# The convolution norm's two means: VectorE sums eight tiles, TensorE multiplies one, and gate pieces and levels run in another order

## The chip, the cores and the metric

The kernel runs on one core of a Trainium2 chip. The metric is the device time of one execution in microseconds (us), as the median of repeated runs; lower is better. TensorE is the matrix engine, VectorE (DVE in the rows) and ScalarE (ACT) are the elementwise engines, GpSimd (POOL) and SyncE (SP) mostly issue transfers here. Every engine runs its own list of instructions in order, and the engines meet only at semaphores.

## The reference, cut to what matters

The kernel computes two transformer blocks over 256 tokens of 1024 channels. The change lies in the second block, where the output of a causal depthwise convolution is layer-normed, beside a chunked linear recurrence and two sets of gates:

```
u = rms_norm_2(h, norm1_g[l]) * (1 + sc1) + sh1
zq, zf, zi, zg, zca, zcb, zga, zgb = jnp.split(u @ w_in[l], IN_SPLITS_2, axis=-1)
o = hgrn2_chunkwise(...)                       # the recurrence
y_a = (rms_norm_2(o) * silu(zg)) @ w_a[l]
glu = zca * sigmoid(zcb)
cv = causal_depthwise_conv(glu, conv_w[l], conv_b[l])    # 31 taps
cv = silu(layer_norm(cv, conv_ln_g[l], conv_ln_b[l]))    # mean and variance over 1024 channels
y_b = cv @ w_b[l]
merged = sigmoid(zga) * y_a + sigmoid(zgb) * y_b
h = h + g1 * (merged @ w_out[l])
h = h + g2 * peer_layer(...)                   # top-k over 16384 experts, rows gathered by index
```

The layer norm needs two means for each token: that of `cv` over 1024 channels, and that of the squared difference from it.

## The kernel before, in words

Activations lie channel by token: a tensor of 1024 channels and 256 tokens is eight column tiles of 128 partitions (channels) by 256 tokens, `[P, KT, SEQ]` with `KT = 8`. In the fast memory of a partition the eight tiles lie behind each other, so the same token of the next tile is 256 floats (1,024 bytes) further on.

A mean over channels therefore runs over partitions and over the eight tiles. TensorE does both at once: for each tile it multiplies by the constant `mean_d` (a 128x128 matrix filled with 1/1024) and accumulates the eight products in one bank of the accumulator memory, `ps[:, LN_BANK]`. Every partition then holds the mean. A full-precision matmul of 128x256 shows as two records in the trace, so eight tiles show as 16.

The stage around it is written out by hand, in one order for each engine. TensorE interleaves three kinds of work: `gate_piece(p)` for 12 weight pieces of the gates (two halves e of eight matmuls each, L2481 to L2491, with `L2489` the matmul), `level(n)` for the eight levels of the recurrence (L2493 to L2511, with `L2505` and, for the last level, `L2509`), and the two means (`L2536` and `L2542`). Then come the products of the recurrence (`L2555` to `L2557`), the dense products `w_b`, `w_a`, `w_out`, and the peer layer.

VectorE prepares each level with `level_in(n)` (L1658, L1659, L1661) and takes each level's result out with `level_out(n)` (L1673, for the last L1676), and between them it runs the convolution (`conv`, L1619) and the norm: subtract the mean (L1700), reciprocal of the root (L1704), multiply (L1706), later the low part `cv_lo` (L1712). `level(n)` waits for `level_in(n)` and for earlier `level_out`s; `level_in(n)` waits for `level(n-1)`.

ScalarE takes each half of a gate piece out of the accumulator with `gate_copy(i)` (L1070), squares the centred values into `sq2` (L1099), takes the root (L1103), the activation (L1106) and the high part (L1109). Half `i` of the gates waits for `gate_copy(i-3)`, because three accumulator banks take turns.

SyncE loads one weight piece of 1 MB for each ring slot that a piece releases (`L639`, four slots), and behind each load it issues copies that build `pairs`, the table of expert rows (L652, L653). The peer layer's gathers on GpSimd (L808) begin once all of `pairs` is written and the first experts are chosen.

Of the kernel before, what the change touches and what calls it, by code (L numbers as in the profile page):

```python
# [25 lines left out]
AX_X = mybir.AxisListType.X  # L26
# [3 lines left out]
KT = D // P  # L30
SEQ = 256
# [14 lines left out]
CONV_K = 31  # L46
# [141 lines left out]
def program(nc, a, out):  # L188
    ctx = ExitStack()
    with ctx:  # L190
# [3 lines left out]
        def sem(name):  # L194
            return ctx.enter_context(nc.semaphore(name))
# [3 lines left out]
        ps = ctx.enter_context(nc.psum_tensor("ps", [P, 8, 512], F32))  # L199
# [25 lines left out]
        def place(at=None):  # L225
            if at is not None:
                spot[0] = at

        def view(*shape):
            n = int(np.prod(shape))  # L230
            assert spot[0] + n <= ARENA, (spot[0], n)
            v = arena[:, spot[0]:spot[0] + n]
            spot[0] += n
            names = "abcd"[:len(shape)]
            if len(shape) == 1:
                return v
            return v.rearrange(f"p ({' '.join(names)}) -> p {' '.join(names)}",
                               **dict(zip(names, shape)))
# [7 lines left out]
        def C(name):  # L246
            at, n = CON[name]
            return con[:, at:at + n]
# [69 lines left out]
        z = view(4, KT, SEQ)  # L318
# [4 lines left out]
        o_h_at = spot[0]  # L323
        o_h = view(KT, SEQ)
        fade = z[:, 2]
        key = z[:, 1]
        place(zi_at)
        zraw_hi, zraw_hi_f = parts("zraw_hi", KT, SEQ + 2)
# [11 lines left out]
        sq2 = view(KT, SEQ)  # L340
# [158 lines left out]
        conv_step = sem("conv_step")  # L499
        ln_mm = sem("ln_mm")  # L500
        ln_act = sem("ln_act")
        lev_mm = sem("lev_mm")
        lev_in = sem("lev_in")
        lev_out = sem("lev_out")
# [51 lines left out]
        LN_BANK = 7  # L556
# [16 lines left out]
        def head_tile(n):  # L573
            return n // 4 * 2 + n % 2, n // 2 % TT
# [240 lines left out]
        def _(act):  # L815
# [192 lines left out]
            for n in range(units):  # L1008
                hd, t = head_tile(n)
# [54 lines left out]
            def gate_copy(i):  # L1064

                if i % 2:
                    act.wait_ge(used, BASE["z_gate"] + i // 2 + 1)
                else:
                    act.wait_ge(z_mm, i // 2 + 1)
                act.activation(gates[:, i // KT, i % KT, :], ps[:, GATE_BANKS[i % 3], 0:SEQ], GATES[i // KT]).then_inc(z_ev, 1)  # L1070
# [19 lines left out]
            for t in range(TT):  # L1090
                for half in range(2):
                    act.activation(zi[:, t, half * 512:(half + 1) * 512], ps[:, t * 2 + half, :], ACT.Copy
                                   ).then_inc(zi_ev, 1)
            for i in range(16):
                gate_copy(i)

            act.wait_ge(cv_step, 1)
            act.wait_ge(diag_mm, 1)
            act.activation(sq2[:, :, :], z[:, 0], ACT.Square).then_inc(ln_act, 1)  # L1099
            for i in range(16, 18):  # L1100
                gate_copy(i)
            act.wait_ge(ln_mm, 2)
            act.activation(rstd[:, 0:SEQ], ps[:, LN_BANK, 0:SEQ], ACT.Sqrt, bias=eps[:, :]).then_inc(ln_act, 1)  # L1103
# [3 lines left out]
                               ).then_inc(ln_act, 1)  # L1107
            act.wait_ge(ln_act, 2 + KT)
            act.activation(cv_hi[:, :, :], z[:, 0], ACT.Copy).then_inc(cv_hi_done, 1)  # L1109
            for i in range(18, 3 * KT):  # L1110
                gate_copy(i)
            def late(n):

# [163 lines left out]
        def _(dve):  # L1277
# [319 lines left out]
            cv = z[:, 0]  # L1597
            TAPS = 2 * (CONV_K - 1)
# [32 lines left out]
            def blocks(x, b, e):  # L1631

                v = x.rearrange("p h t -> p (h t)").rearrange("p (n e b) -> p n e b", e=2, b=b)
                return v[:, :, e, :]
# [13 lines left out]
            def level_in(n):  # L1648

                if n == 0:  # L1650
                    dve.tensor_tensor(q_run, q, fade, ALU.mult).then_inc(lev_in, 1)
                    return
                b = LEVELS[n - 1]
                dve.wait_ge(lev_mm, n)
                dve.wait_ge(lev_in, 2 * n - 1)
                if n >= 2:
                    dve.wait_ge(lev_up, n - 1)
                dve.tensor_tensor(blocks(q_run, b, 1), blocks(q_run, b, 1), spread(b, 0), ALU.mult).then_inc(lev_in, 1)  # L1658
                dve.tensor_tensor(blocks(key, b, 0), blocks(key, b, 0), spread(b, 1), ALU.mult).then_inc(lev_in, 1)  # L1659
                if 2 * b < P:  # L1660
                    dve.tensor_tensor(block_fade[2 * b], faded(b, 0), faded(b, 1), ALU.mult).then_inc(lev_up, 1)  # L1661

            def level_out(n):

                b = LEVELS[n]
                dve.wait_ge(lev_mm, n + 1)
                dve.wait_ge(lev_out, n + 1)
                src = ps[:, LEVEL_BANKS[n % 2]:LEVEL_BANKS[n % 2] + 2, :].rearrange("p k t -> p (k t)")
                if b < P:
                    m = masks[:, n * P:(n + 1) * P].rearrange("p (n b) -> p n b", b=b)  # L1670
                    per = P // b
                    dst = AT[:, :, 0:2, :].rearrange("p h c t -> p h (c t)").rearrange("p h (n e b) -> p h n e b", e=2, b=b)
                    dve.copy_predicated(dst[:, :, :, 1, :], m[:, None, :, :].broadcast_to([P, HEADS, per, b]),  # L1673
                                        src.rearrange("p (h n b) -> p h n b", h=HEADS, b=b)).then_inc(lev_out, 1)
                else:
                    dve.tensor_copy(AT[:, :, 2, :], src.rearrange("p (h t) -> p h t", t=P)).then_inc(lev_out, 1)  # L1676
# [14 lines left out]
            for n in range(1, 4):  # L1691
                level_in(n)
                level_out(n - 1)
                conv(33 if n < 3 else KT // 2 * TAPS)

            level_in(4)
            level_out(3)
            dve.wait_ge(ln_mm, 1)
# [1 line left out]
            dve.tensor_tensor(cv, cv, mean, ALU.subtract).then_inc(cv_step, 1)  # L1700
            level_in(5)
            level_out(4)
            dve.wait_ge(ln_act, 2)
            dve.reciprocal(rstd[:, 0:SEQ], rstd[:, 0:SEQ]).then_inc(cv_step, 1)  # L1704
            dve.wait_ge(cv_step, 2)
# [373 lines left out]
        def _(pe):  # L2079
# [21 lines left out]
            def blk(slot, b):  # L2101
                return ring[:, slot, b * P:(b + 1) * P]
# [117 lines left out]
            for p in range(6):  # L2220
                piece = BASE["w_in"] + p
                for e in range(2):
                    i = 2 * p + e
# [21 lines left out]
            for p in range(2):  # L2245
                piece = BASE["w_in"] + 6 + p
                for e in range(2):
                    half = piece % 2 * 2 + e
                    parts_ready(0, piece, e)
                    for b in range(2):  # L2250
                        k = p * 4 + e * 2 + b
                        wide = slice(b * 512, (b + 1) * 512)
                        for t, (at, n) in enumerate(token_tiles(0, 3)):
                            pe.matmul(ps[0:n, t, :], u_hi[:, k, at:at + n], w_hi[:, half, wide], start=(k == 0), stop=False)
                            pe.matmul(ps[0:n, t, :], u_lo[:, k, at:at + n], w_hi[:, half, wide], start=False, stop=False)
                            mm = pe.matmul(ps[0:n, t, :], u_hi[:, k, at:at + n], w_lo[:, half, wide], start=False, stop=(k == KT - 1))
# [5 lines left out]
            for kind, tiles in ((0, token_tiles(X0, 2)), (1, token_tiles(0, 3))):  # L2262
                for s, (at, n) in enumerate(tiles):
                    for j in range(4):
                        col = 16 * kind + s * 8 + j * 2
                        mm = pe.matmul(ps[0:n, 6, col:col + WIDE].rearrange("p (d e) -> p d e", e=2), sq[:, 4 * kind + j, at:at + n],
                                       two, start=True, stop=True)
# [4 lines left out]
            for b in range(4):  # L2272
                for i in range(2):
                    hd = 2 * b + i
                    for k in range(2):
                        mm = pe.matmul(ps[0:QK, HEAD_BANKS[b], i * SEQ:(i + 1) * SEQ], wuq[:, k, hd * QK:(hd + 1) * QK],
                                       cqn[:, k, :], start=(k == 0), stop=(k == 1))
# [59 lines left out]
            for s, (at, n) in enumerate(token_tiles(0, 3)):  # L2337
                if s:
                    key_rotated(1 + s)
                for hd in range(HEADS):  # L2340
                    col = 16 + s * 8 + hd
                    mm = pe.matmul(ps[0:n, 6, col:col + WIDE], ksq[0:QK, hd, at:at + n], one, start=True, stop=True)
# [14 lines left out]
            for t, (at, n) in enumerate(token_tiles(0, 3)):  # L2357
                mm = pe.matmul(ps[0:n, t, :], ckvn[:, at:at + n], wuv, start=True, stop=True)
# [72 lines left out]
            for p in range(4):  # L2431
# [3 lines left out]
                for e in range(2):  # L2435
                    m = 2 * p + e
                    for b in range(KT):
                        mm = pe.matmul(ps[:, m, 0:SEQ], blk(slot, e * KT + b), oT[:, b, 0:SEQ], start=(b == 0), stop=(b == KT - 1))
# [24 lines left out]
            for p in range(4):  # L2463
                piece = BASE["zi"] + p
                slot = piece % RING
                for e in range(2):
                    half = slot % 2 * 2 + e
                    parts_ready(1, piece, e)
                    for b in range(2):
                        k = p % 2 * 4 + 2 * e + b  # L2470
                        block = slice(b * 512, (b + 1) * 512)
                        for t in range(TT):
# [4 lines left out]
                            mm = pe.matmul(dst, u_lo[:, k, c], w_hi[:, half, block], start=False, stop=(k == KT - 1))  # L2477
                    mm.then_inc(half_used, 1)


            def gate_piece(p):  # L2481
                piece = BASE["z_gate"] + p
                slot = piece % RING
                pe.wait_ge(landed[slot], piece // RING * 16 + 16)
                for e in range(2):
                    i = 2 * p + e
                    pe.wait_ge(z_ev, 4 * KT + max(i - 2, 0))
                    for b in range(KT):
                        mm = pe.matmul(ps[:, GATE_BANKS[i % 3], 0:SEQ], blk(slot, e * KT + b), u[:, b, 0:SEQ],  # L2489
                                       start=(b == 0), stop=(b == KT - 1))  # L2490
                    mm.then_inc(used if e else z_mm, 1)  # L2491
# [25 lines left out]
            for hd in range(HEADS):  # L2517
                for t in range(TT):
                    mm = pe.matmul(ps[:, 1, hd * TT + t:hd * TT + t + WIDE], qk[:, hd, t * P:(t + 1) * P], C("ones")[:, 0:WIDE],
                                   start=True, stop=True)  # L2520
# [9 lines left out]
                gate_piece(2 + 2 * n)  # L2530
            level(3)
            gate_piece(7)

            for m in range(KT):
                pe.wait_ge(conv_step, (m // 2 + 1) * (2 * CONV_K) - 1 + m % 2)
                mm = pe.matmul(ps[:, LN_BANK, 0:SEQ], C("mean_d"), z[:, 0, m, :], start=(m == 0), stop=(m == KT - 1))  # L2536
            mm.then_inc(ln_mm, 1)
            level(4)
            gate_piece(8)
            pe.wait_ge(ln_act, 1)  # L2540
            for m in range(KT):
                mm = pe.matmul(ps[:, LN_BANK, 0:SEQ], C("mean_d"), sq2[:, m, :], start=(m == 0), stop=(m == KT - 1))  # L2542
            mm.then_inc(ln_mm, 1)
            level(5)
            gate_piece(9)
            level(6)
            gate_piece(10)
            level(7)
            gate_piece(11)

            pe.wait_ge(lev_out, len(LEVELS) + 1)
            for hd in range(HEADS):
# [4 lines left out]
                mm = pe.matmul(ps[:, hd // 2, at + P:at + 2 * P], zi[:, 1, c], AT[:, hd, 1, :], start=False, stop=True)  # L2557
# [305 lines left out]
```

## Time and profile before

| | |
|---|---|
| median of 3 runs | 1583.53 us (1583.47 to 1585.16) |
| the profiled execution's own time | 1581.72 us |
| its span, first to last instruction | 1579.8 us |
| mean granted TensorE clock | 0.981 |
| TensorE matmul busy | 1459.6 us (92%) |
| VectorE busy | 1042.9 us (66%) |
| ScalarE busy | 545.8 us (35%) |
| GpSimd busy | 571.0 us (36%) |

The span is the part of the execution that the trace shows; the profiled execution took 1.9 us more than its span. Busy shares are averages over stages with different limits, so that the stage of the change is read by itself.

### The profile page before, as it was taken

The page shows a single profiled execution, that of the slowest core. Times are in us where ns is not written, and L with a number is a line of the kernel's source. Part 1 is how long each engine was busy: PE and PEld are TensorE (multiplying, and loading weights), DVE is VectorE, ACT ScalarE, POOL GpSimd, SP SyncE. Part 2 cuts the span into 40 slices and gives each one's busy share as a digit, 9 for nine tenths or more (in the row PEclk, how much of TensorE's full clock was granted, in tenths as well). Part 3 has the DMA queues.
Part 4 walks back from the last instruction along what each step waited for, and adds up shares of the span by engine and source line. Part 5 has one row for each costly group of instructions (what it writes and reads, how often), then busy time and mean ns, then how long its engine had stood idle before and what let it go on. Part 6 is the DMA issues. An engine that isn't in the chain of part 4 may idle for free.

```text
span 1579.8 us, 22800 instructions
## 1 busy us (share of the span) xinstructions
PE 1459.6 (92%) x8300; PEld 1121.9 (71%) x8300; DVE 1042.9 (66%) x2168; ACT 545.8 (35%) x1128; POOL 571.0 (36%) x382
## 2 busy tenths in 40 slices
PE   8999999999999999999999999898988888788777
PEld 7999997767899999999999985444444443233333
DVE  6655376875743328998954567785858585858556
ACT  6444353463544436442134242221212121212113
POOL 2455338220344441001002225455555445544442
PEclk9999999999999999999999999999999999989999
DMA  9888959996999997999956959999999999999996
GB/s 365 315 327 316 350 212 345 313 325 239 401 382 366 382 372 290 381 398 337 366 213 245 406 213 363 427 426 426 426 427 427 427 426 427 427 427 427 427 427 281
DMA packets 99814, 571.91 MB, mean 362 GB/s; under 512 B 11536, under 2 KB 11664, under 8 KB 50448
## 3 DMA queue, kind: packets, MB, share of 16 engines
q1 hardware_dynamic: 61056, 298.15, 50.8%
q0 software_dynamic: 37520, 268.47, 40.5%
q10 hardware_dynamic: 1152, 4.16, 0.7%
q8 instruction: 52, 0.85, 0.2%
q14 instruction: 34, 0.28, 0.0%
HBM read 569.67 MB, written 135.27 MB: 446 GB/s over the span
## 4 chain that ended last, share of the span: by engine, by line
PE 59%; DMA 24%; DVE 5%; SPq 5%; POOL 3%; issue 2%; ACT 1%; ACTq 0%; POOLq 0%; DVEq 0%
DMA arena<-pairs,eidx 18%; PE ps L2717 12%; PE ps L2098 8%; PE ps L2097 8%; PE ps L2096 8%; PE ps L2489 5%; DMA ring<-pairs,eidx 3%; SPq L653 3%; PE ps L2185 2%; PE ps L2183 2%; PE ps L2184 2%; SPq L652 2%; POOL w_lo L743 2%; DMA arena<-in_ada 2%; PE ps L2608 2%
## 5 line engine op out<-in xcount | busy, mean ns | idle before, releaser
L2717 PE MATMUL ps<-arena 128*128 128x512 f32 x912 | 429.9, 625 | 84.9 <-ACT arena L1238 83.6
L2717 PEld LDWEIGHTS ps<-arena 128*128 128x128 f32 x912 | 177.4, 199 | 322.7 <-issue 206.2
L1950 DVE CUSTOM_DVE_ANT_0 arena<-arena 128x1024 f32<-128x1024 f32 x228 | 275.4, 1224 | 158.1 <-DMA arena<-pairs,eidx 158.0
L808 POOL DMA_INDIRECT arena<-pairs,eidx x227 | 273.3, 1204 | 285.7 <-PE ps L2717 247.2
L743 POOL TENSOR_TENSOR w_lo<-ring,w_hi 128x1024 fp32r<-128x1024 f32 x76 | 208.1, 2740 | 257.3 <-DVE w_lo L1291 173.4
L2096 PE MATMUL ps<-u_hi,w_hi 128*128 128x256 f32 (+1 forms) x912 | 259.3, 284 | 1.8 <-POOL w_lo L743 1.5
L2098 PE MATMUL ps<-u_hi,w_lo 128*128 128x256 f32 (+1 forms) x912 | 259.5, 285 | 0.0
L2097 PE MATMUL ps<-u_lo,w_hi 128*128 128x256 f32 (+1 forms) x912 | 259.2, 284 | 0.0
L828 ACT ACTIVATE w_hi<-ring 128x1024 fp32r<-128x1024 f32 x188 | 197.8, 1056 | 149.3 <-PE ps L2185 71.2
L2096 PEld LDWEIGHTS ps<-u_hi,w_hi 128*128 128x128 f32 x912 | 172.1, 189 | 3.2 <-issue 2.5
L2098 PEld LDWEIGHTS ps<-u_hi,w_lo 128*128 128x128 f32 x912 | 172.3, 189 | 0.0
L2097 PEld LDWEIGHTS ps<-u_lo,w_hi 128*128 128x128 f32 x912 | 171.5, 188 | 0.0
L1291 DVE TENSOR_TENSOR w_lo<-ring,w_hi 128x1024 fp32r<-128x1024 f32 x71 | 89.5, 1260 | 80.8 <-ACT w_hi L828 80.8
L1232 ACT ACTIVATE arena<-arena 128x4 f32<-128x4 f32 (+1 forms) x73 | 15.0, 206 | 351.6 <-DVE arena L1950 351.6
L1238 ACT ACTIVATE arena<-con,arena 128x128 f32<-128x128 f32 x256 | 82.8, 391 | 124.2 <-DVE arena L1974 121.3
L1619 DVE SCALAR_TENSOR_TENSOR arena<-arena,cols 128x256 f32<-128x256 f32 x240 | 98.2, 476 | 0.0
L2185 PE MATMUL ps<-glu_hi,w_lo 128*128 (+2 forms) x320 | 91.0, 284 | 0.0
L2183 PE MATMUL ps<-glu_hi,w_hi 128*128 (+2 forms) x320 | 90.8, 284 | 0.0
L2184 PE MATMUL ps<-glu_lo,w_hi 128*128 (+2 forms) x320 | 90.8, 284 | 0.0
L1374 DVE TENSOR_TENSOR arena<-arena,ps 128x272 f32<-128x272 f32 (+1 forms) x44 | 18.9, 430 | 108.3 <-PE ps L2098 105.6
L1357 DVE SCALAR_TENSOR_TENSOR arena<-arena,silu_c 128x1536 f32<-128x1536 f32 x32 | 67.2, 2105 | 27.0 <-DMA arena<-in_ada 27.0
L2489 PE MATMUL ps<-u,ring 128*128 128x256 f32 x384 | 84.7, 380 | 0.0
(388 smaller groups left out, 2409.7 us busy)
## 6 DMA issues: line engine op xcount, KB each, us to landing
ring<-in_stream SPq DMA_DIRECT2D x121, 1024.0 KB, 7.4
pairs<-in_peer_u SPq DMA_DIRECT2D x128, 512.0 KB, 7.6
pairs<-in_peer_v SPq DMA_DIRECT2D x128, 512.0 KB, 9.1
arena<-in_ada SPq DMA_DIRECT2D x32, 768.0 KB, 6.6
arena<-in_stream SPq DMA_DIRECT2D x8, 1024.0 KB, 9.8
arena<-pairs,eidx POOLq DMA_INDIRECT x227, 17.8
h<-in_x_t SPq DMA_DIRECT2D x2, 544.0 KB, 4.9
ring<-in_stream SPq DMA_DIRECT2D x2, 512.0 KB, 6.8
```

The source lines that it names most:

```text
L743: pool.tensor_tensor(lo[:, half, :], ring[:, slot, e * HALF:(e + 1) * HALF], hi[:, half, :], ALU.subtract).then_inc(used if e else lo_done, 1)
L808: pool.indirect_dma_start(slot_of(n), None, pairs, own).then_inc(landing(n)[0], 16)
L828: act.activation(w_parts(k)[0][:, half, :], ring[:, slot, e * HALF:(e + 1) * HALF], ACT.Copy).then_inc(hi_done, 1)
L1950: dve.tensor_tensor_reduce(row, row, hf[:, n % HEAD_ROWS // TOPK, :], 1.0, 0.0, ALU.mult, ALU.add, dots[:, n % HEAD_ROWS:n % HEAD_ROWS + 1 ...
L2096: pe.matmul(dst, hi[:, half, block], x[0][:, b, 0:w], start=(b == 0), stop=False)
L2097: pe.matmul(dst, hi[:, half, block], x[1][:, b, 0:w], start=False, stop=False)
L2098: mm = pe.matmul(dst, lo[:, half, block], x[0][:, b, 0:w], start=False, stop=(b == KT - 1))
L2183: pe.matmul(ps[:, m, 0:w], w_hi[:, half, block], hi, start=first, stop=False)
L2184: pe.matmul(ps[:, m, 0:w], w_hi[:, half, block], lo, start=False, stop=False)
L2185: mm = pe.matmul(ps[:, m, 0:w], w_lo[:, half, block], hi, start=False, stop=False)
L2489: mm = pe.matmul(ps[:, GATE_BANKS[i % 3], 0:SEQ], blk(slot, e * KT + b), u[:, b, 0:SEQ], start=(b == 0), stop=(b == KT - 1))
L2717: mm = pe.matmul(ps[:, Y_BANKS[j // TOPK] + half, :], diag[:, n % DIAGS, :], slot_of(n)[:, D + half * 512:D + half * 512 + 512], start=(hd ...
```

## The change

VectorE gets two new instructions, `reduce_sum` over the tile axis: one adds the eight tiles of `cv`, right behind the convolution, the other the eight tiles of `sq2`, behind `level_out(4)`. Each writes one tile of 128x256 into `tile_sum`, which lies in the place of `z[:, 3]` (free by then). TensorE multiplies that one tile by `mean_d` for each mean, in place of eight. A new semaphore `ln_sum` tells TensorE that a sum is there.

TensorE's order changes with it: `gate_piece(8)` now stands ahead of the first mean, pieces 9 and 10 ahead of the second mean and of level 6, and piece 11 is split, one half ahead of level 7 and one behind it. ScalarE's `gate_copy` calls move by two to match: 18 of them ahead of the square and 20 ahead of the root, in place of 16 and 18.

```
+        tile_sum = z[:, 3, 0:2, :]
+        ln_sum = sem("ln_sum")
 # ScalarE
-            for i in range(16):
+            for i in range(18):
                 gate_copy(i)
             act.wait_ge(cv_step, 1)
             act.wait_ge(diag_mm, 1)
             act.activation(sq2[:, :, :], z[:, 0], ACT.Square).then_inc(ln_act, 1)
-            for i in range(16, 18):
+            for i in range(18, 20):
                 gate_copy(i)
             act.wait_ge(ln_mm, 2)
...
-            for i in range(18, 3 * KT):
+            for i in range(20, 3 * KT):
                 gate_copy(i)
 # VectorE
+            dve.wait_ge(conv_step, KT // 2 * (TAPS + 2))
+            dve.reduce_sum(tile_sum[:, 0, :], cv.rearrange("p k t -> p t k"), AX_X).then_inc(ln_sum, 1)
             level_in(4)
             level_out(3)
             dve.wait_ge(ln_mm, 1)
...
             level_in(5)
             level_out(4)
+            dve.wait_ge(ln_act, 1)
+            dve.reduce_sum(tile_sum[:, 1, :], sq2.rearrange("p k t -> p t k"), AX_X).then_inc(ln_sum, 1)
             dve.wait_ge(ln_act, 2)
 # TensorE
-            def gate_piece(p):
+            def gate_piece(p, halves=range(2)):
-                for e in range(2):
+                for e in halves:
...
             level(3)
             gate_piece(7)
-            for m in range(KT):
-                pe.wait_ge(conv_step, (m // 2 + 1) * (2 * CONV_K) - 1 + m % 2)
-                mm = pe.matmul(ps[:, LN_BANK, 0:SEQ], C("mean_d"), z[:, 0, m, :], start=(m == 0), stop=(m == KT - 1))
-            mm.then_inc(ln_mm, 1)
+            gate_piece(8)
+            pe.wait_ge(ln_sum, 1)
+            pe.matmul(ps[:, LN_BANK, 0:SEQ], C("mean_d"), tile_sum[:, 0, :], start=True, stop=True).then_inc(ln_mm, 1)
             level(4)
-            gate_piece(8)
-            pe.wait_ge(ln_act, 1)
-            for m in range(KT):
-                mm = pe.matmul(ps[:, LN_BANK, 0:SEQ], C("mean_d"), sq2[:, m, :], start=(m == 0), stop=(m == KT - 1))
-            mm.then_inc(ln_mm, 1)
+            gate_piece(9)
+            pe.wait_ge(ln_sum, 2)
+            pe.matmul(ps[:, LN_BANK, 0:SEQ], C("mean_d"), tile_sum[:, 1, :], start=True, stop=True).then_inc(ln_mm, 1)
             level(5)
-            gate_piece(9)
+            gate_piece(10)
             level(6)
-            gate_piece(10)
+            gate_piece(11, [0])
             level(7)
-            gate_piece(11)
+            gate_piece(11, [1])
```

## Rows read from the trace of the kernel before

**Rows 1.** The page's busy times by engine, and its chain that ended last.

```profile
PE 1459.6 (92%) x8300; PEld 1121.9 (71%) x8300; DVE 1042.9 (66%) x2168; ACT 545.8 (35%) x1128; POOL 571.0 (36%) x382
...
PE 59%; DMA 24%; DVE 5%; SPq 5%; POOL 3%; issue 2%; ACT 1%; ACTq 0%; POOLq 0%; DVEq 0%
```

**Rows 2.** Stretches: length, busy us (instructions) by engine, clock, DMA share, GB/s.

```profile
780.00:800.00 20.00, 20.00 (x125) 18.47 (x124) 17.67 (x33) 3.06 (x4) 0.00 (x0) 1.00 1.00 366
800.00:820.00 20.00, 20.00 (x115) 18.14 (x113) 9.60 (x9) 10.42 (x15) 0.00 (x0) 1.00 0.35 133
...
1200.00:1400.00 200.00, 164.31 (x406) 75.95 (x405) 138.64 (x346) 41.05 (x116) 98.98 (x82) 0.96 1.01 427
```

**Rows 3.** The chain that ended last, 783 to 840: start, length, what.

```profile
784.33 6.96 PE ps L2489 x32
791.29 3.45 PE ps L2536 x16
794.75 3.52 PE ps L2505 x32
798.26 6.96 PE ps L2489 x32
805.23 3.45 PE ps L2542 x16
...
829.64 1.78 PE ps L2509 x16
...
838.33 0.22 PE ps L2555 x2
```

**Rows 4.** VectorE in order of time: start, duration, line, [idle before <-releaser].

```profile
776.51 13.53 DVE L1619 SCALAR_TENSOR_TENSOR arena<-arena,cols 128x256 f32<-128x256 f32 x34
...
794.78 2.29 DVE L1700 TENSOR_TENSOR arena<-arena,ps 128x2048 f32<-128x2048 f32 x1 [1.10 <-PE ps L2536]
798.30 1.23 DVE L1658 TENSOR_TENSOR arena<-arena 128x1024 f32<-128x1024 f32 x1 [1.23 <-PE ps L2505]
...
800.71 1.26 DVE L1673 COPY_PREDICATED arena<-masks,ps 128x1024 f32<-128x1024 uint32 x1
809.22 1.75 DVE L1704 RECIPROCAL rstd<-rstd 128x256 f32<-128x256 f32 x1 [7.25 <-ACT rstd L1103]
...
831.46 1.22 DVE L1676 COPY arena<-ps 128x1024 f32<-128x1024 f32 x1 [3.00 <-PE ps L2509]
```

**Rows 5.** VectorE's groups by shape: the reduce of this size class, mean ns last.

```profile
L1886 DVE TENSOR_REDUCE arena<-arena 128x32 f32<-128x512 f32 x14 | 9.6, 686 | 0.5
```

**Rows 6.** VectorE in order of time: a level_in(1) multiply, masked copies of level 0 and level 2.

```profile
735.27 1.21 DVE L1658 TENSOR_TENSOR arena<-arena 128x1024 f32<-128x1024 f32 x1
...
738.68 2.44 DVE L1673 COPY_PREDICATED arena<-masks,ps 128x1024 f32<-128x1024 uint32 x1
...
775.37 1.24 DVE L1673 COPY_PREDICATED arena<-masks,ps 128x1024 f32<-128x1024 uint32 x1
```

**Rows 7.** ScalarE in order of time: square, last copy, table load, root.

```profile
797.11 1.91 ACT L1099 ACTIVATE arena<-arena 128x2048 f32<-128x2048 f32 x1 [5.39 <-DVE arena L1700]
...
805.26 0.38 ACT L1070 ACTIVATE arena<-ps 128x256 f32<-128x256 f32 x1 [3.07 <-PE ps L2489]
805.66 1.28 ACT L1103 ACT_TABLE_LOAD   x1
808.72 0.47 ACT L1103 ACTIVATE rstd<-ps,eps 128x256 f32<-128x256 f32 x1 [1.77 <-PE ps L2542]
```

**Rows 8.** SyncE in order of time: the first and last of four loads, of gate pieces 8 to 11.

```profile
763.62 0.34 SPq L639 DMA_DIRECT2D ring<-in_stream  x1
...
791.32 0.34 SPq L639 DMA_DIRECT2D ring<-in_stream  x1
```

**Rows 9.** The ring loads of L639, 700 to 960: issue to landing.

```profile
DMA to landing us min/median/max: 4.8/6.4/16.5
```

**Rows 10.** GpSimd in order of time, 700 to 860: its next work after 720.

```profile
841.19 2.42 POOL L743 TENSOR_TENSOR late_lo<-ring,late_hi 128x1024 fp32r<-128x1024 f32 x1 [120.33 <-DVE late_lo L1721]
```

## The prediction

> **What bounds the kernel now.** I read the page's busy times and chain first. TensorE is busy 92% of the span and holds 59% of the chain that ended last; transfers hold 24%, VectorE 5% [rows 1]. Shares over a span mix stages, so I read stretches next. From 780 to 820 us TensorE is busy without a gap at a granted clock of 1.00 (the 2.4 GHz level), while VectorE is busy 17.67 and then 9.60 of 20 us [rows 2]. From 1200 to 1400 us the picture is another: transfers use the whole of the DMA engines at 427 GB/s [rows 2], the gathers of the peer layer. That stage has a fixed amount to move, so whatever is saved ahead of it should move it forward as it is.
>
> Then the chain inside the change's stage. It is TensorE alone, piece behind piece: gate piece 7, the first mean, level 4, gate piece 8, the second mean, and on to gate piece 11 and the recurrence's products at 838.33 [rows 3]. So in this stage TensorE's own work sets the end, and work taken off it is worth its length until another engine is late. Who could be late is VectorE, and its rows carry the rest of the argument [rows 4].
>
> **What is removed.** Each mean occupies the chain for 3.45 us in 16 records, two for each of eight tiles [rows 3]. One tile in place of eight leaves 3.45 / 8 = 0.43 us. Two means save 2 x (3.45 - 0.43) = 6.04 us of TensorE.
>
> **What is moved on TensorE.** No gate matmul and no level is added or dropped: a gate piece stays 6.96 us, a level 3.52, the last 1.78 [rows 3], and splitting piece 11 makes two halves of 3.48. I write the new order from 784.33 on. Gate pieces 7 and 8 end at 798.25. First mean to 798.68, level 4 to 802.20, piece 9 to 809.16, second mean to 809.59, level 5 to 813.11, piece 10 to 820.07, level 6 to 823.59, half of piece 11 to 827.07, level 7 to 828.85, the other half to 832.33, against 838.33: 6.0 us. That holds if nobody is waited for, which is now checked wait by wait.
>
> **The price of a reduce.** The trace of before has no reduce that steps over tiles. Its input is 2048 floats in a partition, each 1,024 bytes from the next one read. From below: a reduce of 512 floats that lie together takes 0.686 us [rows 5], and 1536 more at the rate of the 2048-element subtract, 2.29 us / 2048 = 1.12 ns [rows 4], make 2.4 us. From above: the only instruction here whose price hangs on how its elements lie is the masked copy, 2.44 us at level 0, where it writes every other float, and 1.24 us at level 2, where it writes four together [rows 6]. That is 1.97 times, and 2.4 x 1.97 = 4.7 us. Neither row is this operation: the first has its kind and not its pattern, the second a broken pattern and another kind. A read without any neighbours is nearer to the broken pattern, so I take 4.7 us and keep 2.4 for the range. Other engines don't slow it: GpSimd has nothing to do until 841.19 [rows 10].
>
> The Trainium skill speaks against the change here: Advanced Engine Details and Errata (section SBUF Cachelines) says that the fast memory works in lines of 16 bytes, and that an access which finds a new line each time pays a penalty. No run shows that for a reduce yet; by that rule the reduce is above 2.4 us, and the saving is short of the full 6.0.
>
> **First reduce.** The convolution ends at 776.51 + 13.53 = 790.04 [rows 4]. With 0.05 us for its wait on the last tap, the reduce ends at 794.8 (at 2.4 us: 792.5). TensorE wants it at 798.25 only, because piece 8 stands in between: 3.4 us to spare. Queued behind the reduce on VectorE are level_in(4) and level_out(3). Their like, level_in(5) and level_out(4), ran from 798.30 to 800.71 + 1.26 = 801.97 [rows 4], 3.67 us. So they end at 798.5, before the mean at 798.68: the subtract starts 0.04 us behind the mean, as it did (794.75, 794.78) [rows 3, 4], and ends at 801.0. The square takes 1.91 us [rows 7] and ends at 803.0; ScalarE's copies up to half 17 are done when it starts, as piece 8 ended at 798.25.
>
> **Second reduce.** level_in(5) waits for level 4 (802.20), so with level_out(4) VectorE is busy to 802.24 + 3.67 = 805.9. The square is done by then. The reduce runs to 805.9 + 4.7 = 810.6, and TensorE, through with piece 9 at 809.16, waits 1.5 us. This is the one new stall. At 2.4 us the sum is ready at 808.3 and nothing stalls. In general the stall is the reduce's price less 3.2 us.
>
> **What comes behind it.** With the stall TensorE's second mean ends at 811.1. ScalarE now copies piece 9 (halves 18 and 19) ahead of the root; its last copy comes 0.2 us behind 809.16, then the table load of 1.28 us [rows 7] is through at 810.8, so the root still waits for the mean. Root 0.47 [rows 7], reciprocal 1.75 and multiply about 2.29 [rows 4] put VectorE at 815.8; level_in(6) and level_out(5) take it to 819.5. Level 6 wants level_in(6) at 821.6: covered by the 6.96 us of piece 10. level_in(7) starts when level 6 ends at 825.1 and takes 2.4 us; level 7 wants it behind the half piece, 3.48 us later: 1.1 us to spare. Were the half piece not there, this would cost 2.4 us. level_out(6), cv_lo and level_out(7) then cost 1.3, 2.3 and 1.22 us [rows 4] from 827.5, to 832.4; the recurrence's products want level_out(7) at 833.8. So 1.4 us is the thinnest cover at the end. Halves 20 to 23 of the gates find their accumulator banks free, since ScalarE is through with the activation and high part near 823.
>
> **Transfers.** A released slot starts the next load and two copies into `pairs`. Pieces 8, 9 and 10 release their slots 7 to 10 us earlier, so three loads of `w_b` move forward; the fourth follows piece 11 and moves with it. The loads that the gates need are issued at 763.62 to 791.32 [rows 8] and land after at most 16.5 us [rows 9]: piece 8 by 780.1 for a want at 791.3, piece 11 by 807.8 for a want at 825. The engines have room for what moves forward (share 0.35 from 800 to 820) [rows 2]. I cost this at nothing. Without that room a load would be late for the first `w_b` product, more than 25 us behind its issue.
>
> **Sum.** 6.04 - 1.5 = 4.5 us less at the recurrence's products, and the same at the end. The profiled execution took 1581.72 us (span 1579.8 and 1.9 around it), so it would take 1577.2. The median of the runs stands 1.8 above the profiled one: 1583.53 - 4.5 = 1579.0 us.
>
> **The rivals.** *Full rate:* the reduce doesn't mind the distance, 2.4 us each, no stall: 1583.53 - 6.0 = 1577.5. For it: the reduce reads one input in order, and the multiply of level_in(1), which reads and writes every other float too, takes 1.21 us for 1024 elements [rows 6], where level_in(5), with 16 together, takes 1.23 [rows 4]. Against: they still find two floats next to one another within 16 bytes, and the reduce finds none. The Trainium skill, VectorE: DVE Perf Modes (section on the perf-mode tier table), gives a two-input operation of 2048 floats 2293 ns, which the trace's subtract agrees with (2289 ns), and puts a reduce at the same one-element rate; by that alone the time is this rival's.
>
> *The reduce becomes the bound (slower):* above about 6.1 us the first reduce holds level_in(4) beyond 798.68 and so level 4, and both stalls grow together. Level 4 starts (price - 6.1) late, the second mean about 3 us plus as much again. They eat the 6.04 at about 7.7 us each; at four times 2.4 = 9.6 us the result is some 4 us slower, 1587.5. For it: no row bounds a read at this distance. Against: it needs over three times the contiguous rate, and the worst ratio here is 1.97.
>
> *Nothing arrives:* the gathers wait for the last write into `pairs` or a late weight load, and the gain is spent there: 1583.5. Against: the last load of this stage moves with TensorE, and the DMA engines have room between 800 and 820.
>
> **How the numbers follow.** Forecast 0.52, full rate 0.31, the reduce as the bound 0.07, nothing or under 3 us arriving 0.10. What a measurement of this kernel can tell from no change is about 0.2%, 3.2 us. The forecast (4.5) and full rate (6.0) are faster by more: 0.82 with 0.01 lost to noise; the last case is mostly no change: 0.11; slower 0.07. The range runs from full rate less 1 us of scatter (the three runs spread 1.7) to 2.5 us above the forecast, where a dearer reduce or a gain partly lost would land: 1576.5 to 1581.5.
>
> **What would show it.** Two reduces near 790 and 806 us, by their length 2.4, 4.7 or more; a wait of TensorE ahead of the second mean only, as long as the reduce's price less 3.2; two matmul records for each mean; the recurrence's products at 833.8 (832.3 at full rate); and the same interval from there to the end. The prediction is wrong if level 4, level 6, level 7 or the recurrence's products wait for VectorE, or if the interval behind 838 grows.

## The result and the profile after

The changed kernel took 1574.61 us (median of 6 runs, 1571.06 to 1576.82) against 1583.50 us (6 runs, 1582.66 to 1585.16): ratio 0.9944, 95% interval 0.9932 to 0.9955. That is 8.9 us, where 4.5 were forecast, and below the forecast range. The profiled execution shows less: its span is 1574.1 us, 5.7 under that of before. So the result has two questions: did the stage do what the steps said, and where are the other 3 us?

The chain that ended last in the changed kernel, from gate piece 7 to the recurrence's products (start, length, what), answers to [rows 3].

```profile
783.38 13.87 PE ps L2495 x64
797.24 0.43 PE ps L2541 x2
797.67 3.53 PE ps L2511 x32
801.21 0.02 issue
801.23 0.04 DVE arena L1660
801.27 1.10 issue
802.37 1.22 DVE arena L1661
...
804.90 3.57 DVE arena L1708
808.51 0.70 PE ps L2545 x2
809.21 3.52 PE ps L2511 x32
812.73 6.96 PE ps L2495 x32
819.69 3.52 PE ps L2511 x32
823.21 3.51 PE ps L2495 x16
826.72 1.78 PE ps L2515 x16
828.50 3.46 PE ps L2495 x16
831.96 0.22 PE ps L2557 x2
```

The two means are two records each, pieces 7 and 8 are one stretch, and piece 11 is two halves. From 783.38 to 831.96 are 48.58 us, against 54.00 in [rows 3]: 5.42 less. The chain leaves TensorE in one place, ahead of the second mean (L2545), where it passes over VectorE's level_in(5) and second reduce (L1708); the 1.10 us of `issue` lie within VectorE's work there and are no wait of TensorE. TensorE's own rows in order of time (start, duration, idle before) give the length of that wait.

```profile
801.03 7.12 PE L2495 MATMUL ps<-u,ring 128*128 128x256 f32 x32
808.51 0.70 PE L2545 MATMUL ps<-arena,con 128*128 128x256 f32 x2 [0.36 <-DVE arena L1708]
```

It is 0.36 us, and the mean behind it takes 0.27 more of the chain than the first mean (0.70 against 0.43): 0.63 in all. That is 6.05 - 5.42, where 6.05 us is what the stage gains with no wait in it (the additions below). VectorE's rows answer to [rows 4] and show the price that no row of before had.

```profile
789.12 3.69 DVE L1699 TENSOR_REDUCE arena<-arena 128x256 f32<-128x2048 f32 x1
...
797.71 2.29 DVE L1704 TENSOR_TENSOR arena<-arena,ps 128x2048 f32<-128x2048 f32 x1 [1.27 <-PE ps L2541]
...
803.64 1.25 DVE L1675 COPY_PREDICATED arena<-masks,ps 128x1024 f32<-128x1024 uint32 x1
804.80 3.66 DVE L1708 TENSOR_REDUCE arena<-arena 128x256 f32<-128x2048 f32 x1
...
828.91 1.22 DVE L1678 COPY arena<-ps 128x1024 f32<-128x1024 f32 x1
```

A reduce takes 3.7 us: between the two bounds (2.4 and 4.7), nearer to the middle than to either bound. The last copy (L1678, level_out(7)) ends at 830.1, 1.8 us before the recurrence's products want it. ScalarE's rows answer to [rows 7].

```profile
808.19 0.39 ACT L1072 ACTIVATE arena<-ps 128x256 f32<-128x256 f32 x1 [3.07 <-PE ps L2495]
808.60 1.28 ACT L1105 ACT_TABLE_LOAD   x1
809.89 0.47 ACT L1105 ACTIVATE rstd<-ps,eps 128x256 f32<-128x256 f32 x1
```

The two moved copies delay the table load, and the root now starts behind it without idling: the load ends at 809.88 and the mean at 809.21, where the prediction had the mean last. Nothing on TensorE noticed, since a whole gate piece lies ahead of level 6.

So the stage gave 5.4 us. Behind the products both kernels run the same instructions and took 741.6 us before and 742.3 after. Ahead of the stage they run the same instructions too, and took 1.0 us less in the changed kernel's execution. The other 3 us are not in this pair of traces.

### The profile page after: what moved, and what is told of

Its sections match the earlier page's. It is cut to its first block, busy times and chain, and to the rows that moved or that the text cites. A ratio compares the mean times of both kernels' runs of the same rounds, so it can differ in the third digit from the quotient of the medians.

```text
span 1574.1 us, 22747 instructions
## 1 busy us (share of the span) xinstructions
PE 1456.4 (93%) x8272; PEld 1117.5 (71%) x8272; DVE 1048.2 (67%) x2170; ACT 545.8 (35%) x1128; POOL 565.5 (36%) x382
## 4 chain that ended last, share of the span: by engine, by line
PE 58%; DMA 24%; DVE 6%; SPq 5%; POOL 3%; issue 2%; ACT 1%; ACTq 0%; POOLq 0%; DVEq 0%
DMA arena<-pairs,eidx 15%; PE ps L2719 12%; PE ps L2104 8%; PE ps L2103 8%; PE ps L2102 8%; DMA ring<-pairs,eidx 6%; PE ps L2495 5%; SPq L655 3%; PE ps L2191 2%; PE ps L2189 2%; PE ps L2190 2%; SPq L654 2%; DMA arena<-in_ada 2%; POOL w_lo L745 2%; PE ps L2511 2%
## 5 line engine op out<-in xcount | busy, mean ns | idle before, releaser
L810 POOL DMA_INDIRECT arena<-pairs,eidx x227 | 269.9, 1189 | 289.9 <-PE ps L2719 250.6
```

What stands on the lines that cost most here:

```text
L810: pool.indirect_dma_start(slot_of(n), None, pairs, own).then_inc(landing(n)[0], 16)
```

## The experiments

Two theories of the surplus. **A**: only the stage differs; two long stretches with the same instructions, one ahead of it and one behind, scatter by several us, and the two medians caught them differently. **B**: the changed program gains some 3 us outside the stage as well.

**The changed kernel again**, on three more occasions, and **the kernel before as if it were another**, no edit in either.

> The changed kernel as it is, once more. Its profile showed the stage from 783 us to the recurrence's products 5.4 us shorter, and the stretch behind the products no shorter (742.1 against 741.5 us), while its median was 8.9 us lower. Theory A (only the stage counts, the other 3.5 us is scatter between executions): 5 to 6 us below the kernel before this time, and the stretches ahead of 783 and behind the products scatter by a few us from profile to profile. Theory B (the other 3.5 us belongs to the changed program): 8 to 10 us below again.

> The changed kernel a third time, with no edit. Theory A: stage 48.6 us against 54.0, 5.4 us below before, by 4 to 7 in the medians. Theory B: 8 to 9 us below, as in the two comparisons so far (8.9 and 8.2), with stretches outside the stage that are shorter in the profile too.

> The changed kernel once more with no edit, on another occasion, since its three comparisons gave 8.9, 8.2 and 6.3 us for a stage that is 5.4 us shorter in each profile. Theory A (two stretches with the same instructions scatter by 5 and 3 us): the comparison lies between 4 and 8 us, and the mean over all four comes nearer to 5.4. Theory B (the changed program gains about 3 us outside the stage): 8 us or more.

> The kernel before, unchanged, timed as if it were another kernel: how far a comparison can stand off zero with no cause. In the six profiles so far the stretch ahead of the gate pieces ran 779.5 to 784.3 us and that behind the recurrence's products 740.7 to 742.4 us, with the same instructions. Theory A (scatter of those two stretches): within 2 us of before, and its stage from gate piece 7 to the products 54.0 us. Theory B (a changed program is faster outside the stage): also 0, so that the changed kernel's surplus would have to come back in the next run.

Measured: 1573.21 us against 1581.42 (ratio 0.9947, interval 0.9932 to 0.9962), 1574.79 against 1581.05 (0.9964, 0.9951 to 0.9977), 1575.37 against 1581.53 (0.9968, 0.9950 to 0.9985). The kernel before against itself: 1580.93 against 1581.05 (0.9997, 0.9987 to 1.0007). On the four occasions the medians differ by 8.9, 8.2, 6.3 and 6.2 us, so the surplus over 5.4 doesn't come back as a constant. The intervals of the first two (7.1 to 10.8 and 6.0 to 10.8 us) leave 5.4 out, those of the later two (3.6 to 7.7 and 2.4 to 7.9) hold it.

**The order alone**: the new order of pieces and levels, eight tiles multiplied, no sums.

```
-            dve.wait_ge(conv_step, KT // 2 * (TAPS + 2))
-            dve.reduce_sum(tile_sum[:, 0, :], ...)
...
-            pe.matmul(ps[:, LN_BANK, 0:SEQ], C("mean_d"), tile_sum[:, 0, :], start=True, stop=True).then_inc(ln_mm, 1)
+            for m in range(KT):      # as before
+                ...
```

> The new order of gate pieces and levels, but TensorE multiplies all eight tiles for both means, and there are no sums on VectorE. Theory A: TensorE's work is that of before and no wait opens, so the products start where they did, within 0.5 us of 55 us behind the start of gate piece 7 (54.0 before), and the time is that of before within 2 us. Theory B with the order as the cause (loads of w_b and copies into the pairs table move forward, the stage behind gains): 3 to 4 us below before though the products start no earlier.

Measured: 1581.44 us against 1581.42 (1.0008, 0.9996 to 1.0020), the stage to 0.01 us that of before. The loads that move forward neither gain nor cost anything that these runs can tell; B with the order as its cause is out.

**The sums alone**: sums and one tile, old order.

```
             level(3)
             gate_piece(7)
-            for m in range(KT): ...
+            pe.wait_ge(ln_sum, 1)
+            pe.matmul(ps[:, LN_BANK, 0:SEQ], C("mean_d"), tile_sum[:, 0, :], start=True, stop=True).then_inc(ln_mm, 1)
             level(4)
             gate_piece(8)
```

> The sums on VectorE and one tile for each mean, in the old order of gate pieces and levels. The reduces took 3.7 us in the changed kernel. In the old order nothing covers the first: it ends about 2.5 us behind gate piece 7, and level 4 then waits for level_in(4) as well, so that TensorE loses 4.4 us there and 0.7 to 1 ahead of the second mean. By my steps the products start about 1 us earlier than before in the stage. Theory A: about 1 us faster than before, hardly to be told from it. Theory B with the dropped instructions as the cause: 4 to 5 us faster.

Measured: 1584.60 us against 1581.42 (1.0017, 1.0003 to 1.0030), the stage 4.24 us longer than before. My expectation missed by 5 us. The waits ahead of the first mean and of level 4 came where it put them; the one ahead of the second mean did not come. TensorE in order of time:

```profile
781.65 7.13 PE L2495 MATMUL ps<-u,ring 128*128 128x256 f32 x32
791.24 0.82 PE L2541 MATMUL ps<-arena,con 128*128 128x256 f32 x2 [2.47 <-DVE arena L1699]
793.51 7.09 PE L2511 MATMUL ps<-arena 128*128 128x64 f32 x32 [1.45 <-DVE arena L1661]
800.39 9.57 PE L2495 MATMUL ps<-u,ring 128*128 128x256 f32 x32
```

and the stretches of the same execution (the third column from the right is the granted clock):

```profile
780.00:787.50 7.50, 7.50 (x44) 6.83 (x43) 7.50 (x20) 0.38 (x1) 0.00 (x0) 1.00 1.02 379
787.50:793.50 6.00, 2.10 (x8) 1.07 (x7) 5.97 (x5) 0.38 (x1) 0.00 (x0) 0.85 0.93 326
793.50:800.40 6.90, 6.89 (x33) 6.89 (x33) 3.48 (x3) 1.91 (x1) 0.00 (x0) 0.50 0.77 312
800.40:809.80 9.40, 9.40 (x33) 7.88 (x34) 7.21 (x5) 0.39 (x1) 0.00 (x0) 0.74 0.00 0
```

The waits for the reduce and for level_in(4) are 2.47 and 1.45 us. Behind them level 4 takes 7.09 us where it takes 3.68 with the clock at 1.00, and the gate piece 9.57 where it takes 7.13: the granted clock fell to 0.50, the 1.2 GHz level, after two idle stretches with one short mean between them. Behind 3.9 us of waiting came 5.9 us more in slow work. So the order is not an ornament of the change: in the old order, without piece 8 between piece 7 and the first mean, the sums lose.

**One tile and no sums**: TensorE multiplies the first tile alone and leaves out the other seven, which is the most that the change can give.

```
-            pe.wait_ge(ln_sum, 1)
-            pe.matmul(ps[:, LN_BANK, 0:SEQ], C("mean_d"), tile_sum[:, 0, :], start=True, stop=True).then_inc(ln_mm, 1)
+            pe.wait_ge(conv_step, KT // 2 * (2 * CONV_K))
+            pe.matmul(ps[:, LN_BANK, 0:SEQ], C("mean_d"), z[:, 0, 0, :], start=True, stop=True).then_inc(ln_mm, 1)
```

> The new order with no sums at all: TensorE multiplies the first tile alone for both means, so that the norm's mean and variance are those of one tile in eight. It shows the most that the change can give if the sums cost nothing. Both theories: the stage 6.0 us shorter than before, with no wait ahead of the second mean. Theory A: 6 us below before in time, and within 1 us of the changed kernel. Theory B: 9 to 10 us below before.

Measured: 1573.87 us against 1581.42 (0.9948, 0.9935 to 0.9961); the stage 6.04 us shorter than before. The second mean starts without a wait:

```profile
808.70 0.59 PE L2541 MATMUL ps<-arena,con 128*128 128x256 f32 x2
```

The term 6.04 of the sum is right to a hundredth.

**More work on TensorE in the kernel before**: does a shift of the stage's end reach the end one for one?

```
+            for turn in range(2):
                 for m in range(KT):
                     mm = pe.matmul(ps[:, LN_BANK, 0:SEQ], C("mean_d"), sq2[:, m, :], start=(m == 0), stop=(m == KT - 1))
```

> The kernel before, with the second mean multiplied twice over (16 tiles' products in place of 8; the second pass restarts the sum, so the result is the same). TensorE has 3.45 us more work on the path and no engine anything else. It tests whether a shift of the stage's end reaches the end of the kernel one for one. Theory A: 3.45 us slower (3 to 4 in the stage exactly, 1.5 to 5.5 in the medians). Theory B with a stage behind that responds by more than the shift (8.9 for 5.4): 5.5 us slower or more.

Measured: 1583.98 us against 1581.05 (1.0028, 1.0015 to 1.0040), which is 4.4 us by the ratio, with an interval from 2.4 to 6.3 (the medians alone stand 2.9 apart; the ratio is not their quotient). The chain shows the one row that grew:

```profile
803.81 6.91 PE ps L2543 x32
```

The stage is 3.45 us longer, so the products start that much later in it, and the stretch behind them takes 741.9 us (741.6 and 744.1 in the two profiles of the kernel before). No response beyond the shift shows.

**The price of the stepped read.** The three additions of neighbouring tiles in place of each reduce, twice:

```
-            dve.reduce_sum(tile_sum[:, 0, :], cv.rearrange("p k t -> p t k"), AX_X).then_inc(ln_sum, 1)
+            part = z[:, 3]
+            dve.tensor_tensor(part[:, 0:4], cv[:, 0:4], cv[:, 4:8], ALU.add).then_inc(ln_sum, 1)
+            dve.wait_ge(ln_sum, 1)
+            dve.tensor_tensor(part[:, 4:6], part[:, 0:2], part[:, 2:4], ALU.add).then_inc(ln_sum, 1)
+            dve.wait_ge(ln_sum, 2)
+            dve.tensor_tensor(tile_sum[:, 0, :], part[:, 4], part[:, 5], ALU.add).then_inc(ln_sum, 1)
```

> The changed kernel with each reduce replaced by three additions of tiles that lie together (1024, 512 and 256 elements), in the same place. It tells what the stepped read costs: the additions should take 1.21 + 0.69 + 0.41 us, less overlaps 2.2, plus two waits for the step before, 2.4 us in all, against 3.67 for the reduce. The wait ahead of the second mean (1.1 us in the changed kernel) goes, and the stage is 6.0 us shorter than before, 47.96 as with one tile alone. In time 0.6 us below the changed kernel, which the comparison can't resolve; 6 us below before by theory A, 9 by theory B.

> The kernel with the three additions in place of each reduce, once more, beside the changed kernel on the same chip. The stage was 47.95 us, 0.63 below the changed kernel's 48.58. Expected 0.6 us below the changed kernel and about 6 below before; a comparison of some ten runs can't resolve the 0.6, so only the stage in the profile will show it.

VectorE in order of time, the first sum:

```profile
787.98 1.23 DVE L1700 TENSOR_TENSOR arena<-arena 128x1024 f32<-128x1024 f32 x1
789.24 0.69 DVE L1702 TENSOR_TENSOR arena<-arena 128x512 f32<-128x512 f32 x1
789.97 0.43 DVE L1704 TENSOR_TENSOR arena<-arena 128x256 f32<-128x256 f32 x1
```

From 787.98 to 790.40 are 2.4 us against 3.69 for the reduce, though the additions need three instructions. The stage is 6.05 us shorter than before. The wait ahead of the second mean is gone (it was 0.36 us; the 1.1 us that the expectation names are the chain's `issue`, no wait of TensorE):

```profile
806.84 0.59 PE L2555 MATMUL ps<-arena,con 128*128 128x256 f32 x2
```

In time: 1574.44 against 1581.05 (0.9967, 0.9955 to 0.9979) and 1575.33 against 1581.53 (0.9954, 0.9938 to 0.9970); the 0.6 us beside the changed kernel shows in the trace only, as expected.

Then the reduce itself at other distances, two in one kernel each (s floats from one to the next of a sum). Each sum then adds other floats than the norm needs, and each kernel was run once, so only the lengths of the reduces are read:

```
-            dve.reduce_sum(tile_sum[:, 0, :], cv.rearrange("p k t -> p t k"), AX_X).then_inc(ln_sum, 1)
+            dve.reduce_sum(tile_sum[:, 0, :].rearrange("p (g s) -> p g s", s=4),
+                           cv.rearrange("p k t -> p (k t)").rearrange("p (g i s) -> p g s i", i=8, s=4), AX_X).then_inc(ln_sum, 1)
```

> The changed kernel with other views in the two sums: each still reads 2048 floats and writes 256, but the eight floats of a sum lie together in the first and every other float apart in the second, so the norm's means are of the wrong numbers. If the price of 3.67 us comes from the distance of the floats read: 2.3 to 2.4 us for the first, about the same for the second (two floats in 16 bytes). If it comes from a reduce over eight with 256 outputs, whatever the distance: 3.7 us for both.

> As the one before, with the eight floats of a sum four floats (16 bytes) apart in the first and 16 floats (64 bytes) apart in the second. If a float that has no neighbour within 16 bytes is what costs: 3.7 us for both, as at 1,024 bytes. If the cost grows with distance: less than 3.7 at 16 bytes, more at 64. If it is the reduce itself: 3.7 us here and in the kernel with the near floats too.

VectorE's reduces, one float apart and two floats apart:

```profile
788.85 2.29 DVE L1699 TENSOR_REDUCE arena<-arena 128x256 f32<-128x2048 f32 x1
...
804.53 2.27 DVE L1708 TENSOR_REDUCE arena<-arena 128x256 f32<-128x2048 f32 x1
```

and four and sixteen floats apart:

```profile
791.51 3.82 DVE L1699 TENSOR_REDUCE arena<-arena 128x256 f32<-128x2048 f32 x1
...
807.14 3.61 DVE L1708 TENSOR_REDUCE arena<-arena 128x256 f32<-128x2048 f32 x1
```

Same instruction, same 2048 floats in and 256 out: 2.3 us as long as two floats of a sum lie within 16 bytes, 3.6 to 3.8 us from 16 bytes on, and no more at 1,024 (3.62 to 3.70 in the five profiles that have it). It is a step and not a slope, some 1.6 times. That is what the Trainium skill's Advanced Engine Details and Errata, section SBUF Cachelines, says of 16-byte lines; the page gives no factor, these runs give 1.6. Why 16 bytes took 3.82 us and 64 bytes 3.61 is open.

**All profiles side by side.** Ahead: to the first matmul of L2133 (L2135, L2139 or L2149 where lines moved), the sums for the modulation near 408 us. Stage: from there to the recurrence's products. Behind: from the products to the end. All in us, from the chain, TensorE's rows and the spans.

```
kernel             ahead    stage   behind
before             409.10   429.07  741.6
before again       408.41   429.07  744.1
order alone        404.29   429.07  740.8
changed            408.14   423.66  742.3
changed, 2nd       405.92   423.65  742.5
changed, 3rd       407.72   423.64  743.4
changed, 4th       408.40   423.65  741.3
sums alone         406.58   433.31  741.5
one tile           408.85   423.03  741.0
additions          407.00   423.02  741.8
additions, 2nd     409.38   423.02  741.8
mean twice         407.69   432.52  741.9
steps 1 and 2      407.88   423.02  740.7
steps 4 and 16     410.49   423.60  743.8
```

The middle column repeats to 0.02 us from execution to execution and moves only with the edit. The outer two hold the same instructions in every kernel, and scatter by 6.2 and 3.4 us with no order that follows the edits. The two ends of the first column, in the chains of the order alone and of the steps 4 and 16:

```profile
404.29 5.30 PE ps L2135 x48
```

```profile
410.49 5.30 PE ps L2139 x48
```

Part of that scatter can be read from the same traces. Stretches of the order alone, of the steps 4 and 16 and of the kernel before, in this order (columns as in [rows 2]):

```profile
325.00:375.00 50.00, 47.38 (x372) 33.24 (x370) 35.65 (x135) 35.37 (x148) 8.02 (x16) 1.00 0.91 304
375.00:404.00 29.00, 29.00 (x157) 26.20 (x156) 21.22 (x25) 10.16 (x20) 4.85 (x2) 1.00 0.89 331
```

```profile
325.00:375.00 50.00, 47.67 (x350) 32.95 (x351) 33.05 (x131) 34.75 (x146) 7.90 (x16) 0.90 0.86 282
```

```profile
375.00:404.00 29.00, 25.38 (x126) 22.24 (x125) 20.34 (x24) 9.03 (x19) 2.46 (x1) 1.00 0.85 307
```

From 325 to 375 us the granted clock was 1.00 in the fastest of these executions and 0.90 in the slowest; from 375 to 404 us TensorE was busy for all of 29.00 us in the fastest and for 25.38 in the kernel before. So the executions differ in the granted clock and in TensorE's waits there, in code that no edit touches.

The single runs: 78 of the kernel before range from 1576.7 to 1586.5 us (mean 1581.1), 26 of the changed one from 1570.2 to 1582.7 (mean 1575.0). The difference of the means is 6.1 us with a standard error of 0.6 (if runs are taken as independent), against 5.42 in the stage. Without the first occasion it is 5.7 us (72 runs against 20, standard error 0.7). So theory A stands on the later occasions: no constant 3 us outside the stage shows.

The first occasion remains odd. Its surplus lies mostly on the side of the kernel before: those six runs (1582.66 to 1585.16) have a mean of 1583.8 where the other 72 have 1580.9, while the six changed runs have 1574.6 where the other 20 have 1575.2. Only 14 of the 72 lie at 1582.66 or above, so that six out of six are hardly chance; runs of one occasion seem to belong together, and the standard errors above are then too small. The three later occasions ran on three different chips, and the kernel before has means of 1580.9, 1580.7 and 1581.5 there; the chip of the first is not on record. Why its six runs lay together no run shows.

## Why the prediction was wrong

**What held.** The bound: TensorE alone sets this stage, and its saving is 2 x 7/8 x 3.45 = 6.04 us (6.04 with one tile). The order costs nothing (0.00). One new wait, ahead of the second mean, and none at level 4, level 6, level 7 or the products. The transfers that move forward cost nothing that shows (the order alone). A shift of the products reaches the end as it is (3.45 for 3.45, and 4.4 with an interval from 2.4 to 6.3 in time). "In general the stall is the reduce's price less 3.2 us": 3.66 - 3.2 = 0.46, measured 0.36.

**Where it failed.** The step that failed is the last: "1583.53 - 4.5 = 1579.0", with a range built on "less 1 us of scatter (the three runs spread 1.7)". I took the median of three runs for the kernel's time, and their spread for its scatter. Over 78 runs the kernel before has its mean at 1581.1 and ranges over 9.8 us; the three runs within 1.7 us were a group on the high side, and on the occasion of the result three more runs lay as high (median 1583.50), so that 8.9 us were measured for a stage that gained 5.42. What set that group apart is open; that it does not come back on the other occasions is shown. With 1581.1 and the forecast saving the time would have been 1576.6, with the measured one 1575.7; the changed kernel's 26 runs have a mean of 1575.0. The trace held a warning that I read past: the profiled execution's 1581.72 us lay below all three runs, and I corrected for it as if it were a constant offset.

**Mis-sized beside it.** The reduce's 4.7 us (measured 3.67) made the stall 1.5 us where the wait and the longer mean cost 0.63; that is 0.9 us of saving, and by itself would have left the time within the range. The full-rate rival is out at this distance and right at the distances below 16 bytes, as the prediction's sentence against it has it: the multiplies of level_in(1) find two floats within 16 bytes, the reduce finds none. The masked copy's factor of 1.97 was no measure of the stepped read (1.6). The trace of before had a sign of it, the masked copy of level 1:

```profile
756.83 2.45 DVE L1673 COPY_PREDICATED arena<-masks,ps 128x1024 f32<-128x1024 uint32 x1
```

It writes two floats together and costs as much as level 0, while the reduce with two floats within 16 bytes runs at its full rate. So its price was no measure of the step that slows the reduce; what doubles the masked copy no run here shows. And the root did not wait for the second mean, as the prediction had it, but for the table load; this cost nothing.

**The slower rival** was too mild in its price. It counted stalls at their length; in the sums alone, waits of 2.47 and 1.45 us were followed by a granted clock of 0.50 and 5.9 us of slower work. Where the prediction says of the stalls "They eat the 6.04 at about 7.7 us each", the loss might thus have been greater; no run has such a reduce.

**Open.** Why the granted clock and TensorE's waits ahead of 408 us differ from execution to execution is not known, and nothing was run to change it; nor is it known why the runs of the first occasion sit together.

## What to carry to other kernels

Before a gain of a few us is forecast, measure the scatter of the time itself, over more than three runs and more than one occasion; a stage in the trace that repeats to 0.02 us can tell what ten runs of the whole can't. Work taken off the engine that bounds a stage is worth its length only if what replaces it is covered: here the order, with one gate piece more ahead of the first mean, made the difference between 5.4 us gained and 4.2 us lost in the stage. Where tiles that lie far apart are to be added, try adding whole tiles: here three such additions took 2.4 us and one stepped reduce 3.7.

## What the runs showed of the hardware

A reduce over 2048 floats took 2.27 to 2.29 us with its floats 4 or 8 bytes apart and 3.61 to 3.82 us at 16, 64 and 1,024 bytes: one step between 8 and 16 bytes, and no further rise up to 1,024. And TensorE's waits of 2.47 and 1.45 us, with one mean between them, were followed by a granted clock of 0.50 (the 1.2 GHz level) in which level 4 took 7.09 us in place of 3.68; the changed kernel's single wait of 0.36 us left the following level at 3.52 us in the chain, as before.
